# Moving the stationary tiles of a transformer block to other addresses modulo 256 bytes

**Profile.** The page is one execution under the profiler, slowest core; times in us unless marked ns, Lnnn a source line. Parts: engine busy times, 40 slices in busy tenths (PEclk is TensorE's granted clock), DMA queues, the critical chain, the costliest instruction groups (busy, mean ns, idle before and its releaser), DMA issues.

```text
span 409.1 us, 7200 instructions; the slowest of 8 cores (400.6 to 409.1 us)
## 1 busy us (share of the span) xinstructions
PE 393.3 (96%) x2731; PEld 358.0 (88%) x2731; DVE 284.2 (69%) x559; ACT 262.9 (64%) x524; POOL 0.4 (0%) x5
## 2 busy tenths in 40 slices
PE   4889999999999999999999999999999999999994
PEld 3678797798999999999689999999999998888883
DVE  3576957479898999989775895757667665534335
ACT  4597659889999888666556866636464646443314
POOL 0000000000000000000000000000000000000000
PEclk9989999999999999999999999999999999999999
DMA  8999930067746554115834675555646474855002
GB/s 230 289 288 299 342 124 0 2 224 244 255 115 246 159 203 155 53 53 179 285 118 141 205 219 196 208 203 204 210 145 209 156 265 153 283 189 196 1 0 105
DMA packets 21459, 73.12 MB, mean 179 GB/s; under 512 B 2384, under 2 KB 3120, under 8 KB 21424
## 3 DMA queue, kind: packets, MB, share of 16 engines
q1 hardware_dynamic: 21136, 72.26, 54.5%
q10 hardware_dynamic: 288, 0.39, 0.3%
HBM read 71.60 MB, written 1.05 MB: 178 GB/s over the span
## 4 chain that ended last, share of the span: by engine, by line
PE 84%; DMA 6%; DVE 5%; ACT 3%; issue 1%; SPq 0%; DVEq 0%; ACTq 0%
PE bank L1850 10%; PE bank L1849 10%; PE bank L1851 10%; PE bank L1896 5%; PE bank L1898 5%; PE bank L1897 5%; PE bank L1432 3%; PE bank L1468 3%; DMA raw_f<-pre_feat 3%; PE bank L1434 3%; PE bank L1433 3%; PE bank L1469 3%; PE bank L1479 3%; PE bank L1622 3%; PE bank L1623 3%; PE bank L1624 3%
## 5 line engine op out<-in xcount | busy, mean ns | idle before, releaser
L957 DVE SCALAR_TENSOR_TENSOR wl<-raw,gains,wh 128x512 fp32r<-128x512 f32 (+1 forms) x127 | 91.9, 779 | 18.4 <-ACT wh L561 18.3
L1849 PE MATMUL bank<-ht_hi,wh 128*128 128x256 f32 x352 | 99.1, 281 | 0.1
L1851 PE MATMUL bank<-ht_hi,wl 128*128 128x256 f32 x352 | 98.8, 281 | 0.0
L1850 PE MATMUL bank<-ht_lo,wh 128*128 128x256 f32 x352 | 98.8, 281 | 0.0
L561 ACT ACTIVATE wh<-raw,gains 128x512 fp32r<-128x512 f32 (+1 forms) x127 | 85.4, 739 | 18.4 <-DMA raw<-w_gu 8.8
L1849 PEld LDWEIGHTS bank<-ht_hi,wh 128*128 128x128 f32 x352 | 67.5, 192 | 0.5 <-issue 0.5
L1850 PEld LDWEIGHTS bank<-ht_lo,wh 128*128 128x128 f32 x352 | 66.1, 188 | 0.0
L1851 PEld LDWEIGHTS bank<-ht_hi,wl 128*128 128x128 f32 x352 | 66.1, 188 | 0.0
L955 DVE TENSOR_TENSOR wl<-raw,wh 128x1024 fp32r<-128x1024 f32 x22 | 26.6, 1222 | 21.2 <-ACT wh L559 21.1
L559 ACT ACTIVATE wh<-raw 128x1024 fp32r<-128x1024 f32 x22 | 22.9, 1056 | 24.1 <-PE bank L1898 19.4
L1432 PE MATMUL bank<-kz_hi,p_hi 128*128 128x272 f32 x120 | 36.0, 300 | 0.1
(11 more groups left out here) (244 smaller groups left out, 786.9 us busy)
## 6 DMA issues: line engine op xcount, KB each, us to landing
raw<-w_gu SPq DMA_DIRECT2D x44, 512.0 KB, 4.6
raw<-w_down SPq DMA_DIRECT2D x22, 512.0 KB, 4.2
raw_f<-pre_feat SPq DMA_DIRECT2D x16, 512.0 KB, 6.1
raw_t<-pre_tok SPq DMA_DIRECT2D x16, 512.0 KB, 4.4
raw<-w_in SPq DMA_DIRECT2D x15, 512.0 KB, 8.4
raw<-w_out SPq DMA_DIRECT2D x8, 512.0 KB, 4.8
home<-w_in SPq DMA_DIRECT2D x4, 512.0 KB, 14.0
home<-w_kz SPq DMA_DIRECT2D x4, 272.0 KB, 10.2
```

Source lines behind the costliest of these rows:

```text
L957: e = dve.scalar_tensor_tensor(out=lo[:, c], in0=src[:, c], scalar=g, in1=hi[:, c].bitcast(F32), op0=ALU.mult, op1=ALU.subtract)
L1849: pe.matmul(out, w_hi, hi, start=k == 0 and m % 2 == 0, stop=False)
L1850: pe.matmul(out, w_hi, lo, start=False, stop=False)
L1851: e = pe.matmul(out, w_lo, hi, start=False, stop=k == KT - 1 and m % 2 == 1)
```

**Starting point.**

- time, median of 3 runs: 409.66 us (409.12 to 411.6)
- profiled execution: 410.86 us
- its span, slowest core: 409.1 us (the eight: 400.6 to 409.1)
- PE busy: 393.3 us (96%)
- PE weight loads busy: 358.0 us (88%)
- DVE busy: 284.2 us (69%)
- ACT busy: 262.9 us (64%)
- DMA, mean: 179 GB/s, 73.12 MB
- granted TensorE clock, slowest core: 0.994 to 0.995
- chain that ended last: PE 84%, DMA 6%, DVE 5%, ACT 3%

**Task.**

```python
u = rms_norm(h, mix_norm_g)
proj = u @ w_in                                  # 1024 -> 2320 columns
att = sliding_window_sink_attention(q_a, k_a, v_a, sinks)      # window 128, 16 meta tokens
o_g = gla_chunk_recurrence(q_g, k_g, v_g, log_a)               # gated linear attention, chunks of 64
h = h + jnp.concatenate([rms_norm(att), o_g * silu(r_g)], -1) @ w_out    # 1024 -> 1024
u = rms_norm(h, ffn_norm_g)
h = h + (silu(u @ w_ffn_gate) * (u @ w_ffn_up)) @ w_ffn_down   # 1024 -> 2816 -> 1024
return rms_norm(h[:, CHUNK:], final_norm_g)
```

**Change tried.** Unused tensors are declared between the others, so that those behind them start at a higher address. Nothing else of the program changes: the same instructions, the same sizes, the same waits. Bytes per partition: 64 ahead of the first half's tensors, 320 ahead of mt, 192 ahead of ht, 128 ahead of at, 64 ahead of a.

```diff
     with ExitStack() as early:
         kv = [early.enter_context(nc.sbuf_tensor(f"kv{t}", [P, 512], F32)) for t in range(TILES)]
+    sbuf1("first_gap", [P, 16])
     raw_t2 = sbuf1("raw_t2", [P, D])
     kv_e = sbuf1("kv_e", [P, 256])
     q = [m[:, 512:1024] for m in mix]
@@
+    sbuf2("mt_gap", [P, 80])
     mt_hi = sbuf2("mt_hi", [P, KT, OWN], F32R)
     mt_lo = sbuf2("mt_lo", [P, KT, OWN], F32R)
+    sbuf2("ht_gap", [P, 48])
     ht_hi = sbuf2("ht_hi", [P, KT, OWN], F32R)
     ht_lo = sbuf2("ht_lo", [P, KT, OWN], F32R)
@@
+        sbuf_early("at_gap", [P, 32])
         at_hi, at_lo = sbuf_early("at_hi", [P, KT, KEYW], F32R), sbuf_early("at_lo", [P, KT, KEYW], F32R)
         state = [sbuf_early(f"state{i}", [P, 2, DV]) for i in range(CHUNKS)]
         ds_0 = sbuf_early("ds_0", [P, 2 * DV])
+    sbuf2("a_gap", [P, 16])
     a_hi = sbuf2("a_hi", [P, HT, OWN], F32R)
     a_lo = sbuf2("a_lo", [P, HT, OWN], F32R)
     h = [sbuf2(f"h{t}", [P, D]) for t in range(TILES)]
```

**Predicted.** The prediction took TensorE to set the time, with only 534 products' pitch able to change: 534 x 0 to 3 ns, at most 1.6 us. It forecast 408.6 us, in a range of 402.5 to 413.0.

**Effect.** Run time went down by 1.3%.

The kernel after takes 405.08 us against 409.39 us before, both medians of four runs: a ratio of 0.9869 (95% interval 0.9833 to 0.9904), so it is 1.3% faster. Every ratio in this document is taken over the fast runs alone, which leaves out one of the kernel after (409.99 us), and is not the quotient of the medians (here 0.9895). The time lies within the range, but not in the band of "within 1%" that was called likeliest.

A forecast was written before the change was run, and what follows sets the result against it.

The forecast's parts named there:

- within 1%: The case of a time less than 1% from the kernel before; given a chance of 0.60.
- faster by over 1%: The case of a gain above 1%; given a chance of 0.27, against 0.13 for slower by over 1%.
- TensorE sets the time where the change acts: Down projection, 345-365 us: TensorE busy for all 20.00 us at a granted clock of 1.00; gate and up as full.
- only the pitch of the 534 products of 512 columns can move the end: Products reading x, mt and a, moved to the ring's place; pitch 233 ns; gate, up and key products keep their distance.
- distance matters little: Excess is 9 to 11% at each width and distance, so 534 x 0 to 3 ns, at most 1.6 us.
- the ring's own place: The ring's address, 64 modulo 256, unchanged by the edit; x, mt and a move to it from 0.
- The rival branch that came to 404.9 us: Same place relieves reads: 512-column excess falls from 20 to 11 ns, 534 x 9 ns = 4.8 us; no separate chance given.

**Why the prediction was partly right.**

The forecast was 408.6 us in 402.5 to 413.0, with 0.60 on "within 1%" and 0.27 on "faster by over 1%". The kernel took 405.08 us against 409.39 (ratio 0.9869, 1.3% faster). It is in the range, but the likeliest case was the wrong one, and most of the gain came by a way that the forecast did not have. That the range holds the time is in so far luck.

**The main cause of the measured outcome is h.** The gap ahead of a also moves the tiles of h by 64 bytes, and that takes a slow gait of TensorE away from nearly every core. Before, five of eight cores ran gate and up at 117.8 ns a product and down at 233.3; the other three, with the same program, at 113.3 and 228.9. The gait is fixed when TensorE leaves its last transposes, some 9 us into gate and up, and it lasts through the rest of gate and up and through down. It costs a core 4.4 ns on each of 984 gate/up products (116 us of them at 117.8 ns), 4.3 us, and as much on each of 252 down products, 1.1 us. As the metric is the slowest core, one slow core costs all of it. With h alone moved the kernel took 404.56 us (ratio 0.9862, 0.9813 to 0.9911) and no core was slow in its profiled execution; with the gap ahead of a alone, which moves a, h and all behind them, it was 404.98 us and again no core; with y and what lies behind moved, 409.65 us and six slow cores; with every address of the second half moved by 512 bytes, 409.5 us and seven.

**That TensorE sets the time where the change acts: right.** It is busy for 40.00 us of 40 and 20.00 of 20 in the windows of both kernels, and the time fell with its pitch.

**That only the pitch of the 534 products of 512 columns can move the end: the step that failed.** It assumed that a product's speed depends on its own two tiles alone. The gate and up products, whose tiles stayed 64 bytes apart, gained 14 products in 40 us (342 to 356). The forecast had them in full view as unchanged. What was missed is that the pitch also hangs on what TensorE did before. The row that shows it was there before: the count of 342 in [240, 280] us was read on the slowest core alone, and the cores with spans of 400.6 to 401.3 us have 355 and 356. The distance of the two tiles is not all that counts elsewhere either: the outer products of the prefix, both of whose tiles moved together by 64 bytes, went from 114.8 to 116.7 ns in the mean.

**That the excess over one column per cycle (estimated at 107 and 213 ns for 256 and 512 columns) is 9 to 11% at each width and distance, so distance matters little, 0 to 3 ns a product: wrong as an argument, right in size only without the slow gait.** Of the three numbers that agreed, 118 and 233 ns were taken from a core in the slow gait. The fast cores of the same execution give 113.3 and 228.9 ns, an excess of 6 and 7%, while the key products keep their 126.1 ns (11%) on all eight cores of both kernels. So the agreement was chance. Down at the ring's own place runs at 226.7 ns. That is 2.2 ns under the 228.9 of cores 1, 6 and 7, but 6.6 ns under the 233.3 of those in the slow gait. With a alone moved and h put back the kernel took 407.73 us (ratio 0.9955, 0.9929 to 0.998): 1.8 us, where 252 x 6.6 ns gives 1.7. In the kernel after, where no core is slow, a's place is left with 252 x 2.2 ns = 0.6 us, too little for the times to show: 405.08 us, against 404.56 with h alone moved.

**The rival branch that came to 404.9 us** had the right number by luck. It let the excess of the 512-column products halve, from 20 to 11 ns. In fact those of x and mt brought nothing that the time shows: with the gap of the first half alone the kernel took 409.34 us (ratio 1.0002), with those ahead of mt, ht and at 409.63 us (1.0003). In the first of these the input projections gained about as little (228.8 to 226.7 ns a product, 0.4 us) as the outer products of the prefix lost (0.6 us). In both the V2 products went from 277 to 280 or 281 ns from start to end. In the second kernel at had moved to the other side of the ring's place, in the first it had not moved, so the place of at is not shown to be the reason.

The Trainium skill, "TensorE: Matmul & The Clock Gate", section "Step-by-step: what each phase is for", says that TensorE has two independent read ports to SBUF, one for the stream and one for the weights, and that loading the next weights takes no read bandwidth from the running matmul. The loads do overlap the products here (on the slowest core of the kernel before products are busy for 96% of the span and weight loads for 88%), but the place from which they read is not free of cost: with a alone moved by 64 bytes the same down products went from 233.3 to 226.7 ns, and it is the measurement that decides. Whether that is read bandwidth no run here shows.

What stays open: by which way h acts. TensorE reads h in the transposes just ahead of gate and up and in a last four 3 us into the stage; ScalarE and VectorE read and write it too. No run takes these apart. Two things in the traces narrow it down. Right behind the last transposes of h the 48 products up to those of the root rows are slow about as often at either place of h, on 21 of 48 cores at its old place and on 13 of 32 with it moved. The two places part only at the four transposes of the root rows, behind which 41 of 48 and 1 of 32 are slow. These read tiles that no experiment moved, and no engine touches h meanwhile. On core 0 of the kernel before, ScalarE's last read of h is over at 223.1 us, the four transposes start at 225.15, and h is next used at 392.2:

```profile
221.99 1.04 ACT L873 ACTIVATE squares<-h 128x1024 bf16<-128x1024 f32 x1
...
225.15 0.60 PE L1862 MATMUL bank<-cst,mix 128*128 128x128 f32 x4
```

So it is no collision with reads of h at that moment. Something that TensorE carries along from earlier would fit, but this is argued and was not shown.

**What to carry to other kernels.**

Before a pitch is called a property of an operation, read it on every core: where one program gives 342 products in 40 us on one core and 356 on another at the same granted clock, there may be something to win that no count of operations shows. Where a change moves addresses, list everything that moves with it, also what the stage in question never reads; then put it back piece by piece with a compensating gap, as here 64 bytes ahead of one tile and 192 behind it. A single execution of a kernel can hide such a gait on a lucky core, so compare the counts of all cores and not only the time.

**What the runs showed of the hardware.**

- TensorE, never idle and at a granted clock of 1.00, ran the same 256-column products at 113.3 or 117.8 ns, and 512-column ones at 228.9 or 233.3 ns, with both gaits among the cores of one execution. From the transposes of the root rows on, each of the 80 cores of the ten traces kept its gait for over 100 us of gate and up.
- Within gate and up it changed only at transposes between the products: from 113.3 to 117.8 ns on core 0 of the kernel before, from 117.8 to 113.3 on core 2 of the kernel with h alone moved.
- The key products of the prefix, of 272 columns, stepped at 126.1 ns on every core of both kernels.
- With the stationary tile at the ring's place modulo 256, the 512-column products of down ran at 226.7 ns in either gait, where 64 bytes apart gave 228.9 or 233.3. For the last 24 products of down, of 256 columns, it was the other way round: 120.0 ns at the same place, 113.3 or 117.8 at 64 bytes.
